# One change to the order of work, PSUM pairs and queue order of a two-phase encoder block on eight cores

**Trace summary.** One profiled execution on the slowest core, in us unless ns is written; L12 is line 12 of the kernel. 1 busy time (PEld: TensorE's weight loads), 2 busy tenths in 40 slices (PEclk: granted clock), 3 DMA queues, 4 the chain that ended last, 5 costly groups with the idle time before them and its releaser, 6 DMA issues.

```text
span 1539.7 us, 29892 instructions; the slowest of 8 cores (1530.6 to 1539.7 us)
## 1 busy us (share of the span) xinstructions
PE 1428.1 (93%) x11366; PEld 1064.2 (69%) x11444; DVE 947.1 (62%) x1394; ACT 817.1 (53%) x1205; POOL 36.3 (2%) x71
## 2 busy tenths in 40 slices
PE   3766999999999999999899999999999999999996
PEld 0444777777777767776678777877778877788774
DVE  1547688889888878876534465444554445544454
ACT  1444566766666767764444544445444454344541
POOL 1200000000000000000000000000000000000000
PEclk9897999999999999999999999999999999999998
DMA  9997356565555522146552233222332223322211
GB/s 278 167 213 192 95 140 165 165 172 162 155 164 151 151 103 110 76 173 219 181 217 88 105 137 137 83 85 101 138 137 97 93 101 138 137 83 89 97 56 55
DMA packets 60277, 208.15 MB, mean 135 GB/s; under 512 B 7456, under 2 KB 7712, under 8 KB 54248
## 3 DMA queue, kind: packets, MB, share of 16 engines
q1 hardware_dynamic: 48872, 185.22, 33.5%
q0 software_dynamic: 11264, 21.01, 10.1%
HBM read 158.52 MB, written 79.18 MB: 154 GB/s over the span
## 4 chain that ended last, share of the span: by engine, by line
PE 69%; DVE 12%; DMA 6%; issue 6%; ACT 4%; SPq 1%; DVEq 0%; POOL 0%; ACTq 0%; POOLq 0%
PE ps L832 29%; PE ps L597 16%; PE ps L825 14%; PE ps L590 6%; DMA W<-w_in 2%; DVE G L1407 2%; DVE qk L1329 2%; DMA s_qk<-qk 2%; DMA W<-w_ada 1%; DVE hT L1391 1%; DVE tmm L1594 1%; ACT L1042 1%; DVE T L1563 1%; DVE gu L1399 1%; DVE T L1312 1%
## 5 line engine op out<-in xcount | busy, mean ns | idle before, releaser
L832 PE MATMUL ps<-hT,W 128*128 128x256 bf16 x2048 | 229.0, 273 | 1.9 <-DVE mask L1586 1.7
L597 PE MATMUL ps<-hT,W 128*128 128x256 bf16 x1952 | 223.4, 274 | 5.1 <-DVE W L1391 1.6
L832 PEld LDWEIGHTS ps<-hT,W 128*128 128x128 bf16 x2048 | 199.4, 98 | 28.7 <-issue 3.1
L597 PEld LDWEIGHTS ps<-hT,W 128*128 128x128 bf16 x1952 | 190.7, 98 | 35.8 <-issue 9.0
L1630 DVE SCALAR_TENSOR_TENSOR qk<-qk,ps 128x1024 f32<-128x1024 f32 x32 | 39.1, 1221 | 244.9 <-PE ps L832 244.9
L590 PE MATMUL ps<-W,hT 128*128 128x512 bf16 x580 | 134.4, 384 | 17.0 <-DVE qk L1329 12.6
L825 PE MATMUL ps<-W,vb 128*128 128x512 bf16 x496 | 112.1, 379 | 9.2 <-DVE T L1563 5.9
L825 PE MATMUL ps<-W,hT 128*128 128x512 bf16 x495 | 112.2, 379 | 6.5 <-DVE tmm L1594 6.4
L590 PEld LDWEIGHTS ps<-W,hT 128*128 128x128 bf16 x608 | 58.7, 99 | 84.1 <-issue 22.5
L832 PE MATMUL ps<-Cf,W 128*128 128x256 bf16 x1024 | 114.4, 273 | 0.0
L832 PEld LDWEIGHTS ps<-Cf,W 128*128 128x128 bf16 x1024 | 100.2, 98 | 11.6
(11 more groups left out here) (191 smaller groups left out, 2501.0 us busy)
## 6 DMA issues: line engine op xcount, KB each, us to landing
xt<-x SPq DMA_DIRECT2D x32, 512.0 KB, 5.1
s_qk<-qk SPq DMA_DIRECT2D x16, 1024.0 KB, 4.6
xt<-s_qk SPq DMA_DIRECT2D x16, 1024.0 KB, 4.8
W<-s_wst SPq DMA_DIRECT2D x6, 2048.0 KB, 10.1
W<-w_ada SPq DMA_DIRECT2D x8, 1024.0 KB, 16.3
s_v<-vb SPq DMA_DIRECT2D x16, 512.0 KB, 2.7
s_pr<-prodT SPq DMA_DIRECT2D x16, 512.0 KB, 4.4
hT<-s_hts SPq DMA_DIRECT2D x16, 512.0 KB, 4.1
```

The source lines that it names most:

```text
L597: ins = e.matmul(P[pr][:, m * ST:(m + 1) * ST], lhsT=W[:, kc, c0 + m * 128:c0 + (m + 1) * 128], rhs=h[:, kc, :], start=(kc == 0), stop=(kc ...
L832: ins = e.matmul(P[pr][:, m * ST:(m + 1) * ST], lhsT=W[:, kc, c0 + m * 128:c0 + (m + 1) * 128], rhs=h[:, kc, :], start=(kc == 0), stop=(kc ...
```

**Timings so far.**

| what | value |
|---|---|
| time, median of 2 runs | 1541.2 us (1541.19 to 1541.22) |
| profiled execution: its own time, and its span | 1541.19 us, 1539.7 us |
| spans of the 8 cores | 1530.6 to 1539.7 us |
| TensorE matmul busy | 1428.1 us (93%) |
| TensorE weight load busy (overlaps) | 1064.2 us (69%) |
| VectorE busy | 947.1 us (62%) |
| ScalarE busy | 817.1 us (53%) |
| phase 2, 800 to 1480 us: TensorE busy | 667.92 of 680 us, granted clock 1.00 |
| the same stretch: VectorE, ScalarE busy | 336.43 us, 320.33 us |
| the same stretch: DMA busy share, rate | 0.30, 110 GB/s |
| T update from PSUM, VectorE 128x1024 float32 (L1563) | 1225 ns |
| TensorE waits for h from VectorE (L597 <- L1391), 40 to 790 us | 10.0 us in 8 waits, longest 5.9 |
| store of decayed q and k (1024 KB), median to landing | 4.6 us; the first one issued at 89.57 us lay on the chain for 27.12 us |

**Task.**

```python
def _layer(x, c, ...):
    h = _rmsnorm(x, norm_g) * (1.0 + scale[:, None, :]) + shift[:, None, :]
    p = h @ w_in                       # 8224 columns
    (q, k, v, z_gla, ra_f, ra_b, u, vs, z_gmlp, m_gla, m_gmlp) = _split_cols(p, IN_SPLITS)
    ...
    o = o_fw + o_bw                    # _gla_chunked, both directions, chunks of 64
    o = o * lax.rsqrt(jnp.mean(o * o, axis=-1, keepdims=True) + EPS) * gla_norm_g[None, :, None, :]
    y_gla = (o * jax.nn.silu(z_gla)) @ w_br_gla
    u = jax.nn.gelu(u, approximate=False)
    vs = _layernorm(jax.nn.gelu(vs, approximate=False), gmlp_ln_g, gmlp_ln_b)
    sg = jnp.einsum('gts,bnsgc->bntgc', gmlp_ws, vs) + gmlp_bs.T[None, None, :, :, None]
    y_gmlp = (u * sg * jax.nn.silu(z_gmlp)) @ w_br_gmlp
    merged = jax.nn.sigmoid(m_gla) * y_gla + jax.nn.sigmoid(m_gmlp) * y_gmlp
    return x + gate[:, None, :] * (merged @ w_out)

# _gla_chunked, the parts that the kernel splits over its steps
    attn = jnp.where(mask, jnp.einsum('bhntd,bhnsd->bhnts', q_t, k_t), 0.0)
    chunk_kv = jnp.einsum('bhnsd,bhnsv->bhndv', k_end, v)
    def step(state, inp):
        d, kv = inp
        return d[..., None] * state + kv, state
    o_inter = jnp.einsum('bhntd,bhndv->bhntv', q_t, states)
```

**Change tried.**

- In steps 1 to 15 of phase 2 the key transposes and the copy go away. A transposing DMA (`load_kt`, issued by SyncE behind the loads of q, k and v) brings the keys of the next step, 128 x 1024 bf16, from HBM into `ktok`. Step 0 keeps the old way.
- The last product of a step (`r_bm`) writes pair b first and then pair d; `merge` reads b, then d.
- In phase 2 `tm(b, Wst)` comes straight behind the attention products, and the second `kv` straight behind the first `gla_out`; ScalarE writes the state ahead of the sums of squares. In step 0 `fm(c, Wv)` comes two products earlier.
- The last output product is split by halves of the contraction and of the columns, and so are its residual, norm and stores.
- In phase 1 ScalarE does four of the eight blocks of the evacuation of h (`h_evac2`). Its state copy comes behind the exp/ln of the decays. The gate sums' product moves behind the transposes of h.
- SyncE issues the first q/k store ahead of the first store of h and of seven small loads (`sp_late`), and the mask is copied later, from another tile.

```diff
         qk2 = flat(xts).bitcast(BF16).rearrange("p (k n) -> p k n", k=4)
         vb2 = vb[0]
+        ktokT = flat(ktok).rearrange("p (m t) -> p m t", t=128)
         SbL = xn
...
+        def load_kt(e, s):
+            e.wait_ge(st_qk, 16 * (q_of(s) + 1))
+            e.wait_ge(b_kt, 1)
+            e.wait_ge(r_kv, n_kv(s - 1))
+            e.dma_start_transpose(out=ktokT, in_=qks[s][:, KF * D:(KF + 1) * D]).then_inc(ld_kt, 16)
...
             def ht_store(q):
                 e.wait_ge(d_h, q + 1)
+                if q > NPRE + 1:
+                    e.wait_ge(a_h, q - NPRE - 1)
                 e.dma_start(out=hts[st1(q)[1]], in_=hbuf(q).rearrange("p k t -> p (k t)")).then_inc(st_hT[q % 3], 16)
...
             x_load(3)
+            e.wait_ge(d_kf, 1)
+            e.dma_start(out=qks[st1(0)[1]], in_=flat(qk)).then_inc(st_qk, 16)
             ht_store(0)
             sp_late(e)
             for s in range(1, NST + NPRE + 1):
...
                 if q < NST:
                     g = st1(q)[1]
                     e.wait_ge(d_kf, q + 1)
-                    e.dma_start(out=qks[g], in_=flat(qk)).then_inc(st_qk, 16)
+                    if q >= 1:
+                        e.dma_start(out=qks[g], in_=flat(qk)).then_inc(st_qk, 16)
                     if q % PER:
...
                         load_v(e, s + 1)
+                        load_kt(e, s + 1)
                         load_sb(e, s + 1)
...
+            for k in range(2):
+                j = NST - 1
+                r = (2 * j + k) % 4
+                for n in range(2):
+                    e.wait_ge(v_fin, 2 * j + 2 * k + n + 1)
+                    e.dma_start(out=out[j * ST + k * 128:j * ST + (k + 1) * 128, H[n]], in_=xt2[r][:, H[n]]
+                                ).then_inc(st_o[r], 16)
             for r in range(4):
-                e.wait_ge(st_o[r], 16 * NST // 2)
+                e.wait_ge(st_o[r], 16 * (NST // 2 + r // 2))
...
                 if j > 0 and s < NST:
                     e.wait_ge(d_T, n_state(q, 0) + 1)
-                    if s == GATE_S + 8:
-                        e.wait_ge(g_init, 9)
-                        e.wait_ge(d_ga, 16)
-                        for n in range(2):
-                            for i in range(2):
-                                ins = e.matmul(P[c][0:2, H[n]], lhsT=sel[:, 2 * i:2 * i + 2], rhs=tmm[i][:, H[n]],
-                                               start=(i == 0), stop=(i == 1))
-                        ins.then_inc(p_gt, 1)
-                        e.wait_ge(d_gt, 1)
                     tm(c, Wv, h, 0).then_inc(p_v, 1)
...
+                if s == GATE_S + 8:
+                    e.wait_ge(g_init, 9)
+                    e.wait_ge(d_ga, 16)
+                    e.wait_ge(a_v, 2 * s + 1)
+                    for n in range(2):
+                        for i in range(2):
+                            ins = e.matmul(P[c][0:2, H[n]], lhsT=sel[:, 2 * i:2 * i + 2], rhs=tmm[i][:, H[n]],
+                                           start=(i == 0), stop=(i == 1))
+                    ins.then_inc(p_gt, 1)
                 e.wait_ge(a_u, 2 * j + 2)
                 fm(a, Wzm, hq, 512).then_inc(p_zm, 1)
+                if s == GATE_S + 8:
+                    e.wait_ge(d_gt, 1)
...
             def kv(s, k):
                 for h4 in range(4):
-                    ins = e.matmul(P[d][:, h4 * 256:(h4 + 1) * 256], lhsT=ktok[:, k, h4 * 128:(h4 + 1) * 128],
+                    m = 4 * k + h4 if s == 0 else 2 * h4 + k
+                    ins = e.matmul(P[d][:, h4 * 256:(h4 + 1) * 256], lhsT=ktokT[:, m, :],
                                    rhs=vb2[:, k, h4 * 256:(h4 + 1) * 256], start=True, stop=True)
                 ins.then_inc(r_kv, 1)
...
                     attn(a, 0)
                     e.wait_ge(v_bg, 2 * j + 2)
                     attn(c, 1)
+                    e.wait_ge(ld_h[s % 2], 16 * (s // 2 + 1))
                     e.wait_ge(v_bm, 2 * j + 1)
-                    trans_kf()
-                    e.wait_ge(ld_h[s % 2], 16 * (s // 2 + 1))
+                    tm(b, Wst, h, 0).then_inc(r_zg, 1)
+                    e.wait_ge(ld_v, 16 * (s + 1))
+                    e.wait_ge(ld_kt, 16 * s)
                     e.wait_ge(v_bm, 2 * j + 2)
-                    tm(b, Wst, h, 0).then_inc(r_zg, 1)
+                    kv(s, 0)
                 if 1 <= s < NST:
-                    e.wait_ge(ld_v, 16 * (s + 1))
-                    e.wait_ge(b_kt, s + 1)
-                    kv(s, 0)
                     e.wait_ge(v_cp, 2 * s + 1)
                     e.wait_ge(ld_sb, 16 * (2 * (s + 1) - (s + 1) // PER))
                     gla_out(s, 0)
-                if j >= 0:
+                    if has_kv(s, 1):
+                        e.wait_ge(v_T, n_state(s, 0) + 1)
+                        kv(s, 1)
+                if s == NST:
+                    e.wait_ge(v_bg, 2 * j + 2)
+                    e.wait_ge(v_bm, 2 * j + 1)
+                    for m in range(2):
+                        e.wait_ge(v_mrg, 2 * j + m + 1)
+                        for k in range(2):
+                            for n in range(2):
+                                for kc in range(4 * m, 4 * m + 4):
+                                    ins = e.matmul(P[(c, b)[k]][:, H[n]], lhsT=mrgT[:, kc, k * 128:(k + 1) * 128],
+                                                   rhs=Wzm[:, kc, H[n]], start=(kc == 0), stop=(kc == 7),
+                                                   skip_group_check=True)
+                                if m == 1:
+                                    ins.then_inc(r_wo, 1)
+                elif j >= 0:
                     if j == 0:
                         e.wait_ge(ld_w2[W_O], 16)
-                    if s < NST:
-                        e.wait_ge(v_cp, 2 * s + 2)
-                    else:
-                        e.wait_ge(v_bg, 2 * j + 2)
+                    e.wait_ge(v_cp, 2 * s + 2)
                     e.wait_ge(v_mrg, 2 * j + 2)
                     tm(c, Wzm, mrgT, 0).then_inc(r_wo, 1)
                 if 1 <= s < NST:
-                    if has_kv(s, 1):
-                        e.wait_ge(v_T, n_state(s, 0) + 1)
-                        kv(s, 1)
                     e.wait_ge(v_cp, 2 * s + 2)
                     e.wait_ge(b_zg, 2 * s + 1)
                     gla_out(s, 1)
-                if j >= 0:
-                    if s < NST:
-                        e.wait_ge(v_T, n_kv(s))
-                    else:
-                        e.wait_ge(v_bm, 2 * j + 1)
+                if 0 <= j < NST - 1:
+                    e.wait_ge(v_T, n_kv(s))
                     tm(d, Wzm, mrgT, 1).then_inc(r_wo, 1)
                 if s < NST:
                     if j >= 0:
...
                     else:
                         e.wait_ge(v_T, 2)
                     fm(d, Wqk, h, 0).then_inc(r_ml, 1)
+                    if s == 0:
+                        e.wait_ge(ld_w2[W_MM], 16)
+                        e.wait_ge(b_zg, 2)
+                        fm(c, Wv, h, 0).then_inc(r_mm, 1)
                     e.wait_ge(v_og, 2 * s + 1)
                     fm(a, Wqk, h, 512).then_inc(r_ml, 1)
                     e.wait_ge(v_og, 2 * s + 2)
...
                             ins = e.transpose(out=PB[b][:, kc * ST + k * 128:kc * ST + (k + 1) * 128],
                                               in_=og[k][:, kc * 128:(kc + 1) * 128], identity=ident[:])
                     ins.then_inc(r_ot, 1)
-                    if s == 0:
-                        e.wait_ge(ld_w2[W_MM], 16)
-                    e.wait_ge(b_zg, 2 * s + 2)
-                    fm(c, Wv, h, 0).then_inc(r_mm, 1)
+                    if s >= 1:
+                        e.wait_ge(b_zg, 2 * s + 2)
...
                     e.wait_ge(ld_pr[s % 2], 16 * (s // 2 + 1))
+                    fm(b, Wu, prodT2[s % 2], 0).then_inc(r_bm, 1)
                     e.wait_ge(b_mm, 2 * s + 2)
-                    fm(d, Wu, prodT2[s % 2], 0).then_inc(r_bm, 1)
-                    fm(b, Wu, prodT2[s % 2], 512).then_inc(r_bm, 1)
+                    fm(d, Wu, prodT2[s % 2], 512).then_inc(r_bm, 1)
...
+            def h_evac2(q, pr):
+                seq = st1(q)[0]
+                e.wait_ge(p_h, q + 1)
+                e.wait_ge(p_k, q - 2)
+                if q - 3 >= NPRE:
+                    e.wait_ge(p_zm, 2 * gate_no(q - 3) + 2)
+                e.wait_ge(st_hT[q % 3], 16 * (q // 3))
+                if q == NST - 2:
+                    e.wait_ge(d_gt, 1)
+                for kc in range(4, 8):
+                    ins = e.activation(out=hbuf(q)[:, kc, :], in_=PB[pr][:, kc * ST:(kc + 1) * ST], func=AF.Identity,
+                                       scale=G1T[:, kc, seq:seq + 1], bias=SHT[:, kc, seq:seq + 1])
+                ins.then_inc(a_h, 1)
...
                     act_kt(e, q)
-                    if q % PER:
-                        act_state(e, q, 0)
...
                 if j == 0:
                     act_kt(e, q)
-                    if q % PER:
```

(103 more changed lines are left out.)

7 lines of the change are left out of this document (removed).

**Outcome.** New time over old: 0.9865, so faster.

The kernel took 1520.8 us (median) after the change and 1541.2 us before it. The ratio is 0.9865, with a 95% interval of 0.9851 to 0.9879, so it became 1.35% faster. Executions in which one die ran at a lower granted clock (1661.5 us before, 1604.7 us after, 1654.4 us in the last experiment) are left out of the ratios. The profiled execution has a span of 1520.6 us on its slowest core, but the eight cores now lie 24 us apart (1496.4 to 1520.6), where they lay 9 us apart (1530.6 to 1539.7).

The account below looks back on a forecast made before the run. TensorE was taken to set the time. Gains of 20 us (phase 2), 5.5 (tail), 7 (start) and 5 (h sharing, gate product, start of phase 2) sum to 37.5 us, so 1504 us, range 1494 to 1524 us.

Parts of the forecast that it names:

- the likeliest class: Whole kernel: faster by over 2%, given a chance of 0.66.
- The start: Start: TensorE's 12.6 us wait for q and k shrinks with the store issued earlier; 7 us kept as gain.
- Phase 2: Phase 2, 15 steps: net about 1.35 us off each step, 20 us in all.
- The span from the key transposes to the next product: Phase 2 step: without the transposes and with pair b free, 1.04 us falls away.
- The wait for the state sum (T): Phase 2 step: a gap of about 0.7 us closes; some 0.4 us of wait comes back before the second state product.
- what the transposes cost: Phase 2 step: key transposes counted in TensorE's own sequence, part of the 1.04 us to fall away.
- the transposing DMA would be in time: Phase 2: the DMA finishes in the more than 30 us between the old keys' last read and their next use.
- had feared for every step: Phase 2: DMA late or holding up SyncE's loads; 3 us wait in 15 steps gives about 1549 us, 10 us over 1650.
- The end: Tail: 3.2 us merge wait filled, VectorE and ScalarE chain in halves loses about 2.5 us; together 5 to 6 us.
- the danger (the late loads move behind the store): Start: late loads move behind the earlier q/k store, so only 7 us of the 12.6 us wait is kept.
- the sharing of h, the moved gate product and the start of phase 2: Phase 1 and start of phase 2: these three together give about 5 us more.
- The start of phase 2: Start of phase 2: a gain, counted within the about 5 us shared with h's evacuation and the moved gate product.

Follow-up runs that it names:

- the last experiment: The changed kernel with the second state product behind the first output product again, as in the kernel before; 1516.9 us in one execution.
- the four other kernels with the new order: The changed kernel with one put back each: h on VectorE, earlier state copy, old pair order, second state product's place; 1525.3, 1521.5, 1530.7, 1516.9 us.

**Why the prediction was right and wrong.**

The forecast was 1504 us with 1494 to 1524 us as its range, and 1520.8 us lies in it. The direction was right, the likeliest class was not: the gain is 20.4 us where 37.5 were forecast, 1.35% and not over 2%.

The main cause of the outcome is that every regular step of both phases became shorter because waits of TensorE closed: from 48.25 to 47.48 us in phase 2, where the keys come by DMA and the pairs are swapped, and from 40.78 to 39.79 us in phase 1, where the state copy comes later and ScalarE shares the evacuation of h. With the old pair order alone put back a step of phase 2 was 48.29 us. On the slowest core phase 1 became 11.4 us shorter (15.4 in the median core; on the slowest, TensorE waited 3.3 us near its end for a reload of h), steps 1 to 14 of phase 2 10.6 us, and the last step with the end 5.5 us. The start became 5.2 us and step 0 of phase 2 3.2 us longer, and that kept the gain at about 20 us. Point by point:

**Phase 2 was mis-sized, 20 us forecast, 11 measured.** The forecast took 1.35 us off each step. A step went from 48.25 to 47.48 us, 0.77 us. Two terms were wrong.

- The span from the key transposes to the next product was read as 1.04 us. In the line read for it, the next product's group showed 15 matmuls where 16 run: the first record was missing, and its 0.22 us was shown as idle. On core 1 of the same execution of the kernel before, in full:

```profile
1033.62 0.61 PE L871 MATMUL ps<-ident,xt 128*128 128x128 bf16 x8
1034.44 3.61 PE L825 MATMUL ps<-W,hT 128*128 128x512 bf16 x16 [0.21 <-DVE tmm L1594]
```

  0.82 us, of which 0.77 us came off.
- The wait for the state sum (T) was to close (0.7 us) and return smaller (0.4 us). The group read for it, too, showed 15 of 16 matmuls, so that 0.22 us of the 0.7 was no gap. It was 0.40 us and returned as 0.40 us: the second state product still had to wait for the T update with the same 1.31 us of short products between. With that product put back in its old place the step was 47.44 us, no longer at all.

The forecast also had the wrong picture of what the transposes cost. With the keys brought by DMA and the old pair order, the step took 48.29 us, as before the change. The transposes filled 0.44 us of a wait for pair b, and leaving them out pays nothing while that wait stands; with the pairs swapped as well, 0.77 us came off. What the swap gives with the transposes kept was not measured.

**That the transposing DMA would be in time was right.** On the slowest core 14 of its 15 issues landed within 6.3 to 8.1 us, some 30 us before the keys were read, and the first one after 13.0 us, with 24 us to spare. That first issue held SyncE for 8.2 us, which the prediction had feared for every step, but no wait of TensorE came of it. The Trainium skill, page "DMA: Bandwidth & Descriptors", section "Latency and other measured facts", gives 261 GB/s for a transposing DMA with a non-contiguous middle dimension. The 256 KB here in 6.6 us are 40 GB/s, but that time counts from the issue and behind the loads ahead of it in the same queue, so the two can't be compared closely; no run here shows the transfer alone.

**The end came out close to the forecast.** 5 to 6 us were forecast; step 15 and the end became 5.5 us shorter on the slowest core and 6.2 us in the median one, 0.8 us of which is the step's own gain, so the end by itself gave 4.7 and 5.4 us. The 3.2 us wait for the merge is gone from the changed kernel's waits.

**The start failed, and in sign.** The forecast took a 12.6 us wait for q and k and kept 7 us of it as gain. The wait did fall, to 2.1 us on the slowest core and 0.3 us on the seven others, but a wait of 9 to 12 us for the small loads took its place on every core, and the first spatial product started 5.2 us later on the slowest core. Part of this was there already: the first product of k, ahead of the reordered transfers, started 3.1 us later on that core. That part is probably chance: in the four other kernels with the new order this product came at 78.6 to 79.9 us in the median core, and in the kernel before at 80.3 us. From there to the row-sum product, which needs the small loads, the new order took 38.8 to 41.4 us in the median core, the old one 37.4 and 37.8 us. The prediction named the danger (the late loads move behind the store) and put too small a price on it: it reckoned with the store ahead of them, and not with SyncE standing at the wait for the keys. On core 2 SyncE issued nothing from 71 to 92 us. With the first q/k store put back behind the small loads the kernel took 1512.4 us, 8 us less by the medians and 5 us by the ratios to the kernel before.

The traces show why the standing costs. The Trainium skill, page "DMA: Bandwidth & Descriptors", section "Queues, rings and completion order", says that each DMA engine takes turns, packet by packet, between the queues that have work. The trace agrees: from 86 to 92 us on core 2 of the kernel with the store put back, the weight loads' queue moved 272 packets and SyncE's 274, and in the changed kernel, where SyncE had nothing issued, the weight loads' queue moved 464 packets and SyncE's none. What SyncE issued afterwards still had to share: the two q/k stores from 60 to 135 us on the slowest core took 18.7 us in the median, and the stores of the whole kernel 4.0 us.

**Phase 1 was mis-sized the other way.** About 5 us were put down for the sharing of h, the moved gate product and the start of phase 2; phase 1 alone gave 15.4 us in the median core. The forecast took its size from the rows of waits, 10.0 us in 8 waits for all of h. A regular step lost 0.99 us (40.78 to 39.79), of which 0.31 us is a gap at which the timeline prints no wait, and the step with the gate product 2.4 us (45.86 to 43.42). The forecast hardly looked at the moved state copy: with it alone put back a step took 40.09 us, with h on VectorE alone put back 39.96 us, so either one alone brings most of the gain, and the copy slightly more. The moved gate product was not run alone.

**The start of phase 2 went the wrong way.** The product moved ahead in step 0 waits 3.2 us for ScalarE's silu (L1225, in the waits of L857), where the kernel before waited 1.7 us for the gated output; step 0 is 1.5 us longer in the median core. On the slowest core it is 3.2 us longer: the wait is the same 3.2 us there, but the product behind it took 8.81 instead of 7.15 us, at a granted clock of 0.57 from 769 to 773 us (1.00 on core 0, where it took the 7.15 us). The moved product was not put back alone, so that the move costs these 1.5 us is argued from the waits.

**What to carry to other kernels.**

Before an instruction is moved ahead in an issuing engine's queue, look at what it waits for: everything behind it waits too, and transfers that aren't issued get no share of busy DMA engines. A wait between two dependent products moves with the second one; it shrinks only if more work comes between them. Size a gap by the distance of starts on a core whose groups are complete, not by the printed idle time, and when two engines' work meets in one gap, take away one at a time, since their gains don't add.

**What the runs showed of the hardware that was not expected.**

The cores of one program spread by 24 us (1496.4 to 1520.6) though they do the same work. 18 us of it are there at the first spatial product (151.2 to 169.6 us), and 15.5 us already at the first product of k (75.7 to 91.2 us), behind the weight loads: TensorE's wait for `w_in` was 10.9 us on the core that came last there and none on the core that came first. The regular steps behind it differ by 0.1 us at most. At the first spatial product the spread was 9.6 us in the kernel before, 5.5 us with the small loads issued earlier again, and 8.5 to 16.6 us in the other four kernels, so it changes from execution to execution; what decides it was not tested.

A wait also slowed what came after it. The row-sum product, four matmuls, took 1.88 us on the slowest core of the kernel before (from 125.65 us) and 3.75 us on that of the changed kernel (from 130.60 us), behind its wait of 12.2 us. The granted clock there was 1.00 and 0.50, the levels of 2.4 and 1.2 GHz (stretch, its length, TensorE busy, clock, DMA share, GB/s):

```profile
125.60:127.50 1.90, 1.90 (x7) 1.00 0.97 299
```

```profile
130.60:134.30 3.70, 3.70 (x5) 0.50 0.43 99
```

In the kernel before, the slow stretch lay elsewhere: the product behind the 12.6 us wait, 16 matmuls, took 6.37 us from its start to the next group's, instead of 3.45 us, at a clock of 0.50. The clock's price went with the wait from one product to the other.
